# Ten weight slabs cast from device memory to device memory in scan 0, three in scan 1, instead of stored from the ring

## The chip, the cores and the metric

One Trainium2 chip, all 8 cores, each with its own program and data. The time is that of the slowest core, in device microseconds (us). "Memory" below is device memory (HBM); every core keeps its weights and its scratch there.

## What is computed

One layer of a hybrid decoder for a prompt group (8 sequences of 2048 tokens, one per core) and a sample group (128 single tokens, 16 per core), with the same weights. Cut to what matters:

```python
sc_b, sc_c, sc_x, z, xbc, dt_raw, q, gates = split(rmsnorm(x) @ w_in)
y_a = (sc_b * conv3(sc_c * sc_x)) @ w_sc_out
y_b = group_rmsnorm(ssd_scan(conv4(xbc), dt) * silu(z)) @ w_ssm_out
y_c = attention(q, mem_k, mem_v) @ w_attn_o
x = x + (g_a * y_a + g_b * y_b + g_c * y_c) @ w_merge_o
x = x + (silu(rmsnorm(x) @ w_gate) * (rmsnorm(x) @ w_up)) @ w_down
```

The weights are float32 in memory and are used as bfloat16.

## The kernel before

A core works through its 2048 prompt tokens in four tiles (t = 0 to 3) of 512 tokens. In each tile the stages are: the xbc projection and its convolution; the scan (16 steps, with the projections z, q, A and the sc-out and attention-out blocks OA as filler for TensorE); then the stages behind the scan: OB (8 blocks of ssm-out with its gate), m (merge), gu (gate and up, 11 slabs), d (down, 6 slabs). Sample work is strewn in between.

**The ring.** All weights come in 55 slabs per tile, plus 4 for the memory keys and values, 224 loads in all (`LOADS`). A slab is [128 partitions, up to 4096] bf16, so 1 MiB (A and OB 0.75 MiB, four of the d slabs 0.875 MiB). It goes to slot i % 3 of a ring of three buffers `WR`. When TensorE comes to the first step that uses slab i (`first_slabs`), slab i + 2 is loaded into the slot that slab i - 1 has left.

**Two kinds of load.** A load from the f32 pack `wpk` must cast, so POOL issues it (`cast_load`, L1922 to L1931) on its own queue q0. A load from the bf16 scratch `wsc` is a plain copy that SP issues (`load_slab`, L2080 to L2086) on queue q1. Which it is, `from_f32` says (L82). A copy gets into `wsc` by `store_slab` (L2075 to L2078): SP waits until the slab has landed in its slot and stores it from there. `STORE_AT` (L79) names the tile in which a slab is stored: tile 0 for every second slab (27 of them), tile 1 for the others of the groups xb, z, q, A and OA (14), and never (NT) for the others of OB, m, gu and d (14), which are cast anew in each tile. That makes 115 cast loads, 109 plain loads and 41 stores.

**Order and waits.** Every engine walks the same list `ORDER` and issues its own share in that order. `cast_load(i)` waits on POOL until TensorE has finished slab i - 3 (`SLAB_DONE`) and until a store out of that slot has landed (`w_st`). `load_slab(i)` waits on SP for the store of its own copy, for TensorE, and for the slot's store. SP's other transfers (x_prompt, norm rows, results, sample scratch) are in the same in-order queue. In the scan POOL computes at the steps "prep" (L1966), "decay" (L1976), "S3" (L1982, L1984) and "YO" (L1995); the "prep" steps, 16 in a tile, are spread over the scan.

TensorE's lines: L739 the projections xbc, q, A, the gates, gate and up, L831 z, L969 the OA blocks, L986 ssm-out (OB), L996 merge (m), L1035 down (d), L796 dt of the next tile, L744 the sample's share of a slab, L1142 and L1148 the sample's state work in tiles 1 and 2.

Of the kernel before, what the change touches and what calls it, by code (L numbers as in the profile page):

```python
# [15 lines left out]
NT = SEQ // T  # L16
# [3 lines left out]
NSLOT = 3  # L20
# [3 lines left out]
def slab_plan():  # L24


    plan = {}
    off = 0

    def put(name, parts):  # L30
        nonlocal off
        n = sum(kch * nc_ for _, _, kch, _, nc_ in parts)
        plan[name] = (off, n, parts)
        off += 128 * n
    for c in range(2):
        put(("mk", c), [("w_mem_k", 0, 8, c * 512, 512)])
    for c in range(2):
        put(("mv", c), [("w_mem_v", 0, 8, c * 512, 512)])
    put(("dt",), [("w_in", 0, 8, C_DT, 32)])
    for c in range(6):  # L40
        put(("xb", c), [("w_in", 0, 8, C_XBC + c * 512, 512)])
    for c in range(4):
        put(("z", c), [("w_in", 0, 8, C_Z + c * 512, 512)])
    for h in range(2):
        put(("q", h), [("w_in", 0, 8, C_Q + h * 512, 512)])
    for c in range(8):
        put(("A", c), [("w_in", 0, 8, C_SCC + c * 128, 128), ("w_in", 0, 8, C_SCX + c * 128, 128),
                       ("w_in", 0, 8, C_SCB + c * 128, 128)])
    for c in range(8):
        put(("OA", c), [("w_sc_out", 0, 8, c * 128, 128), ("w_in", 0, 8, C_G + c * 128, 128),  # L50
                        ("w_attn_o", 0, 8, c * 128, 128), ("w_in", 0, 8, C_G + 2048 + c * 128, 128)])
    for c in range(8):
        put(("OB", c), [("w_ssm_out", 0, 16, c * 128, 128), ("w_in", 0, 8, C_G + 1024 + c * 128, 128)])
    for c in range(2):
        put(("m", c), [("w_merge_o", 0, 8, c * 512, 512)])
    for f in range(11):
        put(("gu", f), [("w_ffn_gate", 0, 8, f * 256, 256), ("w_ffn_up", 0, 8, f * 256, 256)])
    for c in range(2):
        for q, (k0, kn) in enumerate(DSPLIT):
            put(("d", c, q), [("w_ffn_down", k0 * 128, kn, c * 512, 512)])  # L60
    return plan, off
# [3 lines left out]
PLAN, WTOT = slab_plan()  # L65
TILE_SLABS = [k for k in PLAN if k[0] not in ("mk", "mv", "dt")]
_q = TILE_SLABS.index(("q", 0))
TILE_SLABS[_q:_q + 10] = [("q", 0), ("q", 1)] + [("A", c) for c in range(8)]
MEM_SLABS = [k for k in PLAN if k[0] in ("mk", "mv")]
# [3 lines left out]
LOADS = [(t, k) for t in range(NT) for k in (LATER_SLABS if t else TILE_SLABS)]  # L73
for _n, _k in enumerate((("mk", 0), ("mk", 1), ("mv", 0), ("mv", 1))):
    LOADS.insert(2 + 2 * _n, ("mem", _k))
LOAD_NO = {k: i for i, k in enumerate(LOADS)}

NCAST = len(MEM_SLABS) + len(TILE_SLABS)
STORE_AT = {k: 0 if n % 2 else 1 if k[0] in ("xb", "z", "q", "A", "OA") else NT for n, k in enumerate(TILE_SLABS)}  # L79


def from_f32(i):  # L82


    return i < NCAST or LOADS[i][0] <= STORE_AT[LOADS[i][1]]

# [350 lines left out]
def build():  # L439
    nc = bass.Bass("TRN2", target_bir_lowering=False)  # L440

    def din(name, shape):
        return nc.dram_tensor(name, list(shape), F32, kind="ExternalInput").ap()
# [6 lines left out]
    wpk = din("wpk", [WTOT])  # L450
    wsc = nc.dram_tensor("wsc", [WTOT], BF16, kind="Internal").ap()
# [30 lines left out]
    def S(name):  # L482
        if name not in sems:
            sems[name] = E(nc.semaphore(name))
        return sems[name]

    def sb(name, shape, dt=F32):
        return E(nc.sbuf_tensor(name, list(shape), dt))
# [37 lines left out]
    xb = [sb("xb%d" % i, [128, 3 + T], BF16) for i in range(2)]  # L526
# [138 lines left out]
    def loaded(i):  # L665


        sem = ("w_cl%d" if from_f32(i) else "w_ld%d") % (i % NSLOT)
        return S(sem), 16 * sum(1 for k in range(i % NSLOT, i + 1, NSLOT) if from_f32(k) == from_f32(i))
# [1248 lines left out]
    def pool_program(eng):  # L1918
# [3 lines left out]
        def cast_load(i):  # L1922
# [7 lines left out]
            src = bass.AP(tensor=wpk.tensor, offset=off, ap=[[n, 128], [1, n]])  # L1930
            eng.dma_start(out=WR[i % NSLOT][:, 0:n], in_=src).then_inc(loaded(i)[0], 16)  # L1931

        def load_kv(u):

            if u < NSB:
                out, src = KV[u % 3], ckT[u]
            else:
                out, src = Vs[u % 3], cv_in[u - NSB].rearrange("(m p) c -> p m c", p=128)
            eng.dma_start(out=out, in_=src).then_inc(S("kv_ld%d" % (u % 3)), 16)
# [4 lines left out]
        off, n, _ = PLAN[("dt",)]  # L1944
# [7 lines left out]
        for step in ORDER:  # L1952
            kind = step[0]
            for slab in first_slabs(step):
                i = LOAD_NO[slab] + NSLOT - 1
                if i < len(LOADS) and from_f32(i):
                    cast_load(i)
            if kind == "prep":
                _, t, p = step
                n = t * 16 + p  # L1960
                g, j = divmod(p, 4)
                pool.wait_ge(S("dsd"), t + 1)
                pool.wait_ge(S("xT_a"), (t + 1) * 10)
                pool.wait_ge(S("xT_d"), (t + 1) * 10)
# [3 lines left out]
            elif kind == "decay":  # L1968
                _, t, p = step
                n = t * 16 + p  # L1970
# [6 lines left out]
            elif kind == "S3":  # L1977
                _, t, p = step
                n = t * 16 + p
                i = n % 2  # L1980
# [4 lines left out]
            elif kind == "YO":  # L1985
                _, t, p = step
                n = t * 16 + p
# [9 lines left out]
            elif kind == "s_kv":  # L1997
                t = step[1]
                pool.wait_ge(S("fin"), 4 * t)
                for u in range(2):  # L2000
                    load_kv(NSB * (t - 1) + u)
            elif kind in ("s_k", "s_v") and step[2] + 2 < NSB:
                u = NSB * (step[1] - 1) + step[2]
                pool.wait_ge(S("s_kv"), u)
                load_kv(u + 2)
            elif kind == "s_w" and step[2] == 0:
                t = step[1]
# [5 lines left out]
            elif kind == "s_w":  # L2013
                t = step[1]
# [29 lines left out]
    def stored(i, slot):  # L2044

        return sum(1 for k in range(i + 1) if LOADS[k][0] == STORE_AT.get(LOADS[k][1], -1) and k % NSLOT == slot)

    def sp_program(eng):
        sp = Eng(eng)
# [21 lines left out]
        def scratch(name):  # L2071
            off, n, _ = PLAN[name]
            return bass.AP(tensor=wsc.tensor, offset=off, ap=[[n, 128], [1, n]])

        def store_slab(i):  # L2075
            name = LOADS[i][1]
            sp.wait_ge(*loaded(i))
            eng.dma_start(out=scratch(name), in_=WR[i % NSLOT][:, 0:PLAN[name][1]]).then_inc(S("w_st%d" % (i % NSLOT)), 16)  # L2078

        def load_slab(i):  # L2080
            name = LOADS[i][1]
            first = LOAD_NO[(STORE_AT[name], name)]
            sp.wait_ge(S("w_st%d" % (first % NSLOT)), 16 * stored(first, first % NSLOT))
            sp.wait_ge(*SLAB_DONE[i - NSLOT])
            sp.wait_ge(S("w_st%d" % (i % NSLOT)), 16 * stored(i - NSLOT, i % NSLOT))
            eng.dma_start(out=WR[i % NSLOT][:, 0:PLAN[name][1]], in_=scratch(name)).then_inc(loaded(i)[0], 16)  # L2086
# [15 lines left out]
        for step in ORDER:  # L2102
            kind = step[0]
            for slab in first_slabs(step):
                i = LOAD_NO[slab]
                if slab[0] == STORE_AT.get(slab[1], -1):
                    store_slab(i)
                if i + NSLOT - 1 < len(LOADS) and not from_f32(i + NSLOT - 1):
                    load_slab(i + NSLOT - 1)
            if kind == "gate" and step[2:] == (1, 2):  # L2110
                t = step[1]
                k = NRM_USES.index(("ffn", t))
# [4 lines left out]
            if kind == "mg" and step[2:] == (0, 0):  # L2117
                t = step[1]
# [8 lines left out]
            elif kind in ("mk", "mv"):  # L2127
                _, cbk, mc = step
                n = cbk * 2 + mc
                k = n + 4 * (kind == "mv")  # L2130
                sp.wait_ge(S("mem_cp"), k + 1)
                out = pmk if kind == "mk" else pmv
                eng.dma_start(out=out[mc * 128:(mc + 1) * 128, cbk * 512:(cbk + 1) * 512], in_=mem_stage(k)).then_inc(S("yo%d" % (k % 2)), 16)
            elif kind == "fin":
                _, t, j = step
# [25 lines left out]
            elif kind == "ldx":  # L2161
                _, t, last = step
# [13 lines left out]
            elif kind == "s_w" and step[2] == 0:  # L2176
                t = step[1]
# [48 lines left out]
    @block.gpsimd  # L2226
    def _(eng):
        pool_program(eng)
# [86 lines left out]
```

## Time and profile before

| | |
|---|---|
| median of 3 runs | 2018.63 us (2017.82 to 2019.33) |
| the profiled execution | 2030.3 us, span 2028.7 us on core 1, the slowest |
| spans of the eight cores | 2000.6 to 2028.7 us |
| TensorE matmul busy | 92% of the span |
| VectorE, ScalarE, GpSimd busy | 49%, 44%, 21% |
| transfers | 348.97 MB landed, 172 GB/s in the mean |
| cast loads WR<-wpk of 1 MiB | 73, median 12.2 us from issue to landing |
| plain loads WR<-wsc of 1 MiB | 71, median 6.5 us |
| stores wsc<-WR of 1 MiB | 27, median 10.7 us |

How to read it: a matmul's record is longer than its share of the time, because matmuls overlap in the pipeline; 512 columns take 0.213 us at 2.4 GHz, the clock's upper level, and twice that at 1.2 GHz. The granted clock is given as a share of full speed. A wait "A <- DMA B" is idle time of the engine ahead of A that ended when transfer B landed. The transfer share is the mean of the 16 transfer engines. Tile 0 from its first ssm-out matmul to the first matmul of tile 1 is 354 to 582 us of the span; the same stages are 852.5 to 1059.1 us in tile 1 and 1333.8 to 1534.8 us in tile 2. Scan 0 is 130 to 354 us.

### The profile page before, as it was taken

To read this page: it belongs to the slowest core of one execution; us is meant where nothing else is said; L and a number is where in the kernel's file an instruction comes from. 1 tells how busy PE (TensorE), PEld (TensorE's weight loads), DVE (VectorE), ACT (ScalarE), POOL (GpSimd) and SP (SyncE) were. 2 spreads that over 40 slices of the span, in tenths; PEclk is the share of its full clock that TensorE was granted. 3 is DMA by queue.
4 is the path that set the end of the run, shared out by engine and by line. 5 is a ranking of instruction groups with operands and counts; after the bars stand their busy time and mean duration, and the time that the engine had idled before them with its cause. 6 is when DMAs were issued, how large, how long until landed. Compare 5 with 4: busy or idle time off the path is not lost.

```text
span 2028.7 us, 37209 instructions; the slowest of 8 cores (2000.6 to 2028.7 us)
## 1 busy us (share of the span) xinstructions
PE 1864.9 (92%) x12258; PEld 933.5 (46%) x12258; DVE 985.1 (49%) x2208; ACT 901.7 (44%) x2042; POOL 429.8 (21%) x570
## 2 busy tenths in 40 slices
PE   4999989878889999988999999998999999999998
PEld 2544544343444554434444454444444445554543
DVE  4347786132234787523425488724334468743212
ACT  4445664023245666313517576513425567532211
POOL 0013342000000443203310144302221063310000
PEclk9999999989999999999999999999999999999999
DMA  8687668999879787988975455587985333265453
GB/s 190 113 193 160 135 139 187 187 215 186 183 183 219 176 199 172 222 222 214 258 195 181 123 143 141 146 219 197 248 220 209 117 106 109 91 183 145 117 135 100
DMA packets 63178, 348.97 MB, mean 172 GB/s; under 512 B 7136, under 2 KB 8800, under 8 KB 36864
## 3 DMA queue, kind: packets, MB, share of 16 engines
q0 software_dynamic: 27968, 161.30, 43.7%
q1 hardware_dynamic: 35024, 185.29, 26.6%
q8 instruction: 105, 1.72, 0.3%
q14 instruction: 81, 0.66, 0.1%
HBM read 405.18 MB, written 69.56 MB: 234 GB/s over the span
## 4 chain that ended last, share of the span: by engine, by line
PE 70%; DMA 15%; DVE 5%; issue 5%; ACT 4%; POOL 0%; DVEq 0%; ACTq 0%; SPq 0%; POOLq 0%
PE ps L739 35%; DMA WR<-wpk 10%; PE ps L1035 5%; PE ps L969 5%; PE ps L831 4%; PE ps L986 4%; DMA wsc<-WR 3%; PE ps L813 3%; PE ps L744 1%; PE ps L858 1%; PE ps L856 1%; PE ps L996 1%; PE ps L909 1%; ACT yb L1227 1%; DMA YN<-x_prompt 1%
## 5 line engine op out<-in xcount | busy, mean ns | idle before, releaser
L739 PE MATMUL ps<-G,WR 128*128 128x512 bf16 (+1 forms) x4160 | 938.4, 376 | 44.2 <-DMA WR<-wpk 35.8
L739 PEld LDWEIGHTS ps<-G,WR 128*128 128x128 bf16 x4160 | 398.4, 99 | 461.1 <-issue 84.7
L1931 POOL DMA_DIRECT2D WR<-wpk x115 | 63.7, 554 | 851.5 <-PE ps L744 244.4
L1520 DVE SCALAR_TENSOR_TENSOR sA<-sA,ps 128x512 f32<-128x512 f32 x96 | 66.0, 687 | 238.8 <-PE ps L986 148.8
L1514 DVE TENSOR_TENSOR HB<-sA,ps 128x512 bf16<-128x512 f32 x88 | 60.1, 687 | 246.1 <-PE ps L739 186.5
L1320 ACT ACTIVATE Ltt<-ps,nbi 128x128 bf16<-128x128 f32 x512 | 146.5, 375 | 53.3 <-PE ps L858 52.7
L1035 PE MATMUL ps<-WR,HB 128*128 128x512 bf16 x704 | 157.2, 384 | 10.7 <-DMA WR<-wpk 6.7
L1429 ACT ACTIVATE sA<-ps 128x512 f32<-128x512 f32 x88 | 52.1, 597 | 184.9 <-PE ps L739 184.7
L969 PE MATMUL ps<-G,WR 128*128 128x512 bf16 x512 | 120.9, 379 | 5.2 <-DVE G L1754 4.6
L831 PE MATMUL ps<-WR,G 128*128 128x512 bf16 x512 | 119.4, 383 | 3.1 <-DVE PTt L1514 3.1
L986 PE MATMUL ps<-YN,WR 128*128 128x512 bf16 x512 | 117.7, 383 | 0.0
L1035 PEld LDWEIGHTS ps<-WR,HB 128*128 128x128 bf16 x704 | 68.6, 99 | 97.2 <-issue 19.1
L813 PE MATMUL ps<-xb,dg 128*128 128x512 bf16 x384 | 99.5, 382 | 2.1 <-DVE dg L1517 1.3
L1195 ACT ACTIVATE G<-ps 128x512 bf16<-128x512 f32 (+2 forms) x69 | 47.8, 712 | 107.0 <-PE ps L766 76.0
L1514 DVE TENSOR_TENSOR X<-X,ps 128x512 f32<-128x512 f32 x32 | 21.9, 686 | 133.5 <-PE ps L1035 133.5
L1966 POOL TENSOR_TENSOR xddt<-HB,dsd 128x512 bf16<-128x512 bf16 x64 | 67.5, 1054 | 82.9 <-DVE Btok L1626 74.3
L1195 ACT ACTIVATE xb<-ps 128x512 bf16<-128x512 f32 x96 | 57.6, 600 | 59.8 <-PE ps L739 59.6
L1415 ACT ACTIVATE sA<-ps 128x512 f32<-128x512 f32 x64 | 38.2, 597 | 103.0 <-PE ps L739 82.5
L1616 DVE COPY histB<-xb 128x3 bf16<-128x3 bf16 x96 | 19.7, 205 | 130.4 <-ACT xb L1195 128.4
L1422 ACT ACTIVATE sA<-ps 128x512 f32<-128x512 f32 x32 | 19.1, 597 | 137.1 <-PE ps L739 137.1
L986 PEld LDWEIGHTS ps<-YN,WR 128*128 128x128 bf16 x512 | 50.8, 99 | 62.9 <-issue 4.5
L1982 POOL TENSOR_TENSOR gst<-gst,eps 128x1 f32<-128x1 f32 x64 | 13.5, 211 | 312.2 <-ACT ynbt L1334 312.2
(258 smaller groups left out, 2812.8 us busy)
## 6 DMA issues: line engine op xcount, KB each, us to landing
WR<-wpk POOLq DMA_DIRECT2D x73, 1024.0 KB, 12.2
WR<-wsc SPq DMA_DIRECT2D x71, 1024.0 KB, 6.5
wsc<-WR SPq DMA_DIRECT2D x27, 1024.0 KB, 10.7
WR<-wpk POOLq DMA_DIRECT2D x32, 768.0 KB, 9.2
WR<-wsc SPq DMA_DIRECT2D x32, 768.0 KB, 5.5
G<-st_ssmT POOLq DMA_DIRECT2D x12, 1024.0 KB, 13.2
sssmT<-G POOLq DMA_DIRECT2D x12, 1024.0 KB, 10.3
wsc<-WR SPq DMA_DIRECT2D x12, 768.0 KB, 5.6
```

Of the source, the lines that this page charges most:

```text
L739: ins = pe.eng.matmul(bank[:, t0:t0 + cn], w3[:, k, c0:c0 + 128], G1[:, k, t0:t0 + cn], start=k == 0, stop=k == 7)
L813: ins = pe.eng.matmul(bank[:, :], dg[n % 2][:, k, :], xb[n % 2][:, k:k + T], start=k == 0, stop=k == 3)
L831: ins = pe.eng.matmul(bank[:, :], G1[:, k, j * 128:(j + 1) * 128], w3[:, k, :], start=k == 0, stop=k == 7)
L969: ins = pe.eng.matmul(bank[:, :], w3[:, k, :], src[:, k, :], start=k == 0, stop=k == 7)
L986: ins = pe.eng.matmul(bank[:, :], w3[:, k, :], YN[:, k, :], start=k == 0, stop=k == 15)
L1035: ins = pe.eng.matmul(banks[j][:, :], hT_v[:, k0 + k, j * 128:(j + 1) * 128], w3[:, k, :], start=k0 + k == 0, stop=k0 + k == 21)
L1195: return act.eng.activation(out=out, in_=in_, func=AF.Copy, scale=scale)
L1320: ins = act.eng.activation(out=Lt[n % 3][:, hh, :], in_=BANK[step][:, hh * 128:(hh + 1) * 128], func=AF.Exp, bias=nbi[:, h0 + hh:h0 + hh + 1])
L1514: return dve.eng.tensor_tensor(out=out, in0=in0, in1=in1, op=op)
L1520: return dve.eng.scalar_tensor_tensor(out=out, in0=in0, scalar=scalar, in1=in1, op0=op0, op1=op1)
L1931: eng.dma_start(out=WR[i % NSLOT][:, 0:n], in_=src).then_inc(loaded(i)[0], 16)
L1966: eng.tensor_tensor(out=xdd[n % 2].rearrange(h8, h=8), in0=xs_v[:, j, g * 512:(g + 1) * 512].rearrange(h8, h=8), in1=fap(dsd4[:, j, g * 8: ...
```

## The change

`STORE_AT` keeps only slabs of xb, z, q, A and OA, 14 stored in tile 0 and 14 in tile 1. The 13 odd slabs of the groups behind the scan, which were stored out of the ring in tile 0, are cast by a new transfer `convert`, f32 `wpk` to bf16 `wsc`, without going through SBUF: ten (4 OB, 1 m, 5 gu) at the first ten "prep" steps of scan 0, three (d) at the first three of scan 1. POOL issues each ahead of the waits of that step. The ten are then loaded plain by SP in every tile, tile 0 included; the three d slabs are still cast in tile 0 and loaded plain from tile 1 on. In numbers: 105 cast loads, 119 plain loads, 28 stores and 13 converts. SP waits for all converts of a scan (`w_cv0`, `w_cv1`) before the first load that needs one.

```diff
-NCAST = len(MEM_SLABS) + len(TILE_SLABS)
-STORE_AT = {k: 0 if n % 2 else 1 if k[0] in ("xb", "z", "q", "A", "OA") else NT for n, k in enumerate(TILE_SLABS)}
+STORE_AT = {k: 0 if n % 2 else 1 for n, k in enumerate(TILE_SLABS) if k[0] in ("xb", "z", "q", "A", "OA")}
+CONVERT = {0: [k for n, k in enumerate(TILE_SLABS) if n % 2 and k[0] in ("OB", "m", "gu")],
+           1: [k for n, k in enumerate(TILE_SLABS) if n % 2 and k[0] == "d"]}
+PLAIN_FROM = {k: t + 1 for k, t in STORE_AT.items()}
+PLAIN_FROM.update({k: t for t in CONVERT for k in CONVERT[t]})
...
-    return i < NCAST or LOADS[i][0] <= STORE_AT[LOADS[i][1]]
+    t, name = LOADS[i]
+    return t == "mem" or t < PLAIN_FROM.get(name, NT)
...
+        def convert(name):
+            off, n, _ = PLAN[name]
+            rows = [[n, 128], [1, n]]
+            eng.dma_start(out=bass.AP(tensor=wsc.tensor, offset=off, ap=rows), in_=bass.AP(tensor=wpk.tensor, offset=off, ap=rows)).then_inc(S("w_cv%d" % PLAIN_FROM[name]), 16)
...
                 g, j = divmod(p, 4)
+                if p < len(CONVERT.get(t, [])):
+                    convert(CONVERT[t][p])
                 pool.wait_ge(S("dsd"), t + 1)
...
-            first = LOAD_NO[(STORE_AT[name], name)]
-            sp.wait_ge(S("w_st%d" % (first % NSLOT)), 16 * stored(first, first % NSLOT))
+            if name in STORE_AT:
+                first = LOAD_NO[(STORE_AT[name], name)]
+                sp.wait_ge(S("w_st%d" % (first % NSLOT)), 16 * stored(first, first % NSLOT))
+            else:
+                sp.wait_ge(S("w_cv%d" % PLAIN_FROM[name]), 16 * len(CONVERT[PLAIN_FROM[name]]))
```

## Rows read from the trace of the kernel before

A row of windows has the window, its length, then for TensorE (PE), its weight loads (PEld), VectorE (DVE), ScalarE (ACT) and GpSimd (POOL) busy us with the number of instructions, the granted clock, the transfer engines' busy share, and GB/s. A row of lines gives the line, engine and operation, names, shapes and count, then busy us and mean ns of one, then idle time before them. A row of the timeline gives start, us, engine, line, operation and the idle time before.

**Rows 1.** the page's chain of the whole span, shares by line
```profile
PE ps L739 35%; DMA WR<-wpk 10%; PE ps L1035 5%; PE ps L969 5%; PE ps L831 4%; PE ps L986 4%; DMA wsc<-WR 3%; PE ps L813 3%; PE ps L744 1%; PE ps L858 1%; PE ps L856 1%; PE ps L996 1%; PE ps L909 1%; ACT yb L1227 1%; DMA YN<-x_prompt 1%
```

**Rows 2.** the chain in 354:582 us, shares by line
```profile
by line: DMA WR<-wpk 51.4%; DMA wsc<-WR 19.4%; PE ps L739 16.0%; PE ps L986 4.6%; PE ps L1035 4.0%; PE ps L996 3.1%; issue 2.6%; DVE sCt L1520 0.6%; ACT L1199 0.6%; ACT yb L1227 0.5%; DVE X L1520 0.3%; PE ps L766 0.3%; ACT nst L1199 0.1%; A
```

**Rows 3.** waits in 354:582: TensorE, then POOL (us, times, longest)
```profile
PE ps L739 <- DMA WR<-wpk: 22.0, 8, 5.5
PE ps L996 <- DMA WR<-wpk: 8.1, 2, 4.6
PE ps L1035 <- DMA WR<-wpk: 4.8, 3, 3.0
...
POOL WR L1931 <- DMA wsc<-WR: 119.7, 11, 16.9
```

**Rows 4.** windows: the stages behind the scan in tiles 0, 1, 2
```profile
354.00:582.00 228.00, 189.24 (x892) 87.33 (x890) 48.38 (x65) 47.23 (x76) 13.19 (x25) 0.92 0.93 194
852.50:1059.10 206.60, 189.63 (x1000) 88.30 (x998) 68.61 (x98) 57.15 (x84) 45.87 (x58) 0.97 0.86 225
1333.80:1534.80 201.00, 188.40 (x995) 87.86 (x994) 65.43 (x94) 56.23 (x81) 46.96 (x58) 0.97 0.89 229
```

**Rows 5.** TensorE's lines in tile 0, in tile 2; tile 2's slab waits
```profile
L996 PE MATMUL ps<-WR,HB 128*128 128x512 bf16 x64 | 17.2, 430 | 8.1 <-DMA WR<-wpk 8.1
...
L996 PE MATMUL ps<-WR,HB 128*128 128x512 bf16 x64 | 14.5, 379 | 2.1 <-DVE HB L1514 1.8 <-DMA WR<-wsc 0.3
L1142 PE MATMUL ps<-BT,E 32*128 32x512 bf16 x24 | 8.7, 382 | 0.6 <-DVE HB L1514 0.5
L1148 PE MATMUL ps<-sB,Btok 128*128 128x1 bf16 x48 | 1.6, 163 | 0.2 <-ACT Btok L1195 0.2
...
PE ps L739 <- DMA WR<-wpk: 5.2, 2, 2.7
...
PE ps L739 <- DMA WR<-wsc: 0.8, 1, 0.8
```

**Rows 6.** windows: the first part of scan 0
```profile
130.00:178.00 48.00, 42.93 (x343) 22.25 (x342) 32.43 (x68) 25.70 (x53) 8.89 (x10) 0.96 0.83 182
178.00:250.00 72.00, 69.61 (x642) 39.15 (x641) 52.73 (x111) 49.48 (x147) 32.43 (x44) 1.00 0.69 148
```

**Rows 7.** queues in 354:582: packets, MB, share of the 16 engines
```profile
q0 software_dynamic: 3838, 25.65, 70.6%
q1 hardware_dynamic: 3389, 18.36, 22.5%
```

**Rows 8.** POOL in scan 0: all preps (L1966), then two cast loads
```profile
L1966 POOL TENSOR_TENSOR xddt<-HB,dsd x16: 1033/1054/1057, 134.5 to 312.8; 128x512 bf16<-128x512 bf16 x16
...
248.91 0.62 POOL L1931 DMA_DIRECT2D WR<-wpk  x1 [1.39 <-PE ps L744]
...
266.72 0.61 POOL L1931 DMA_DIRECT2D WR<-wpk  x1 [2.64 <-PE ps L744]
```

**Rows 9.** transfers issued in 178:250: count, KB, median us to landing
```profile
WR<-wpk POOLq DMA_DIRECT2D x8, 768.0 KB, 8.7
```

**Rows 10.** scan 1: a window, then one load of POOL, one of SP
```profile
642.00:702.00 60.00, 58.93 (x408) 30.20 (x407) 35.53 (x74) 37.78 (x96) 19.39 (x25) 1.00 0.83 200
...
662.11 0.53 POOL L1931 DMA_DIRECT2D WR<-wpk  x1 [13.65 <-PE ps L831]
...
677.77 15.18 SPq L2086 DMA_DIRECT2D WR<-wsc  x2
```

**Rows 11.** the page's queues and its memory total
```profile
q0 software_dynamic: 27968, 161.30, 43.7%
q1 hardware_dynamic: 35024, 185.29, 26.6%
HBM read 405.18 MB, written 69.56 MB: 234 GB/s over the span
```

**Rows 12.** whole span, issues: the one sizeable memory-to-memory transfer
```profile
sssmc<-st_sconv SPq DMA_DIRECT2D x1, 384.0 KB, 6.6
```

## The prediction, made before the changed kernel was run

> **What bounds the kernel now.** I read the chain that ended last first. Over the whole span TensorE's lines lead it, and of the transfers two stand out, "WR<-wpk" with 10% (f32 weights cast into a ring slot) and "wsc<-WR" with 3% (the store of the bf16 copy out of the slot) [rows 1]. So I looked for the stretch in which these two lie on the chain. It is tile 0 from its first ssm-out matmul (354 us) to the first matmul of tile 1 (582 us): there the chain is 51% cast loads and 19% stores [rows 2]. TensorE waits 22.0 + 8.1 + 4.8 = 34.9 us for cast slabs in it, and POOL, which must not reload a slot before its store has landed, stands 119.7 us behind stores, 11 times [rows 3]. The 16 transfer engines are 0.93 busy. The reader is to compare this with the same stages of tiles 1 and 2, where every second slab comes as bf16 from wsc and no copy is stored: 206.6 and 201.0 us instead of 228.0, though each does sample work that tile 0 hasn't [rows 4]. The scan of tile 0 (130 to 354 us) is the other place: no wait of TensorE for WR there, and the transfer engines 0.83 busy in 130:178 and 0.69 in 178:250 [rows 6].
>
> **What the change does to the stages behind scan 0.** Thirteen stores of OB, m, gu and d slabs go. Ten odd slabs of OB, m and gu come in tile 0 as a plain 1 MiB (or 0.75 MiB) load by SP; the six d slabs are still cast, but none is stored. For OB, m and gu that is exactly the mix of tile 2, so tile 2 is the control. Its 201.0 us hold 24 L1142 and 80 L1148 matmuls that tile 0 hasn't; 24 x 0.213 us (512 columns at 2.4 GHz; the 382 ns of the row overlap) = 5.1 us, and of the small ones 48 are busy for 1.6 us, so 80 for some 2.7 [rows 5]. I round the two to 7. That leaves 194 us, and **228 - 194 = 34 us gained**. Tile 1 as the control gives 206.6 - 7 = 199.6, so 28. The other end: tile 2 still waits 5.2 + 0.8 us for WR [rows 5] and shares the engines with 1 MiB state transfers that tile 0 has not, so 34 + 6 = 40. All six d slabs cast in tile 0, where the control casts three, speaks for the lower end. Bounds 28 to 40.
> Of the 34, 29 are waits (34.9 - 6.0) and 5 are matmuls that no longer run at the low clock after a wait: the granted clock of the stretch is 0.92 against 0.97 [rows 4], and L996 has a mean of 430 ns against 379 [rows 5]. So a microsecond of waiting for a slab costs 34/29 = 1.18 us. I use this factor below.
> SP gets the ten plain loads in its in-order queue. What it stands before there (the x_prompt loads behind the last ssm-out block, the norm rows) is the same in tile 2, so the control holds it. The new wait for the ten casts (w_cv0) comes with the load of OB slab 1, two slabs ahead of the ssm-out stage at 354 us; the last cast is issued near 242 us (below), so some 90 us cover it, and I price it at nothing. A store that SP issued ahead of its plain loads goes too. POOL's ten issues are 0.6 us each on an engine 32.4 us busy of 72 [rows 6]: nothing.
>
> **What the ten casts cost scan 0.** Cast n is issued ahead of "prep" n; the 16 preps (L1966) run from 134.5 to 312.8 us, one in 11.9 us [rows 8]. The first is due at 134, the last, 9, at 134.5 + 9 x 11.9 = 242; all ten fall in 130:250. Sizes: four of 0.75 MiB and six of 1 MiB, 9 MiB together.
> The price p of 1 MiB isn't in the trace: nothing there casts from device memory to device memory. The nearest row is the cast load, the same f32 read on the same POOL queue: in 354:582 q0 is 70.6% of 228 us for 25.65 MB, 6.28 us per MB or **6.6 us per MiB** [rows 7]. The low end is a read of 2 MiB at the price of plain traffic: q1 has 22.5% of 228 us for 18.36 MB, 2.9 us per MiB, so 5.9. The high end counts both sides, read as a cast load and write as a store: 6.6 + 2.9 = 9.5. I take 6.6, since a cast load also reads and writes at once.
> Idle transfer time: 48 x 0.17 = 8.2 us and 72 x 0.31 = 22.3 us [rows 6]. What may be late without a stall: the load issued at 248.91 is wanted when the slab before it is finished, which is when the load two further on goes out, 266.72 us, so 17.8 us later [rows 8]; a load of this size takes 8.7 us to land [rows 9]; slack 9.1 us. So the stall is 9p - 8.2 - 22.3 - 9.1 = **9p - 39.6**: 19.8 us at 6.6, 13.5 at 5.9, 45.9 at 9.5.
> A TensorE that is late for a slab finds its other inputs ready. It is idle 5.1 + 2.4 = 7.5 us in the two windows [rows 6]; I credit half, 3.7. (19.8 - 3.7) x 1.18 = **19 us lost**. The stores of the scan's own odd slabs share the engines and will land later, which is why I credit no more.
>
> **What the three casts cost scan 1.** d slabs of 0.875 MiB, 2.6 MiB x 6.6 = 17.3 us, issued ahead of the tile's first three preps. The engines are 0.83 busy in 642:702, so 10.2 us are free; the load issued at 662.11 is wanted at 677.77, when SP may reload the slot of the slab before it, 15.7 us later [rows 10]; it lands in 8.7 [rows 9], slack 7.0. 17.3 - 10.2 - 7.0 = **0**; at 9.5 per MiB it is 24.9 - 17.2 = 7.7 us. Their stores are gone from tile 0, which is in the 34; they are read 350 us later.
>
> **Sum.** -34 + 19 + 0 = -15 us. The profiled execution took 2030.3 us (span 2028.7), 0.6% above the median of 2018.63; the windows are its own, and I carry the difference over unscaled: 2030.3 - 15 = 2015, as a median **2004 us**.
>
> A rule that speaks against the change: the whole-kernel row shows 405.18 + 69.56 MB of device-memory traffic in 0.703 of 2028.7 us of queue time, 333 GB/s [rows 11]. The Trainium skill ("HBM Reference", Specifications) says that a core gets about 358 GB/s while the pair's other core streams too. A cast of 1 MiB moves 3.15 MB there, so 8.8 us by that rule, an estimate from the page; with it the stall formula gives 39.6 us instead of 19.8. Whether the bound is that traffic or the engines' reading the trace leaves open, since a cast load (2.1 MB in 6.6 us, 318 GB/s) fits both.
>
> **Rivals.**
> (A) The forecast, 0.42: p between 5.9 and 7.5. At 7.5: 27.9 - 3.7 = 24.2, x 1.18 = 28.6; at 5.9: 11.6. So 34 - 28.6 = 5 to 34 - 11.6 = 22 us gained, 1996 to 2013; with the 28 and 40 of the gain, 1990 to 2019.
> (B) Slower, 0.27: device-memory traffic is the bound. By the row, 3.15 MB at 333 GB/s are 9.4 us, the same as both sides added [rows 11]. The stall is 45.9 + 7.7 - 7.5 (all of the idle time credited) = 46, x 1.18 = 54, less 34: +20, **2039 us**. It decides from where the stall eats the gain: (9p - 39.6 - 3.7) x 1.18 = 34 at p = 8.0. For it: all eight cores are in scan 0 together. Against it: POOL's order paces the casts, as a late scan issues them later.
> (C) The casts hide, 0.20: the idle slivers between transfers take more than the mean shares allow, and no WR wait shows in scan 0. Then the gain stands alone: 28 to 40, **1985 us**. For it: scan 0 has not one WR wait, and a load lands in half its lead. Against it: 59 us of work go into 30.5 us of idle time.
> (D) The gain is not there, 0.11: with the stores gone, the cast slabs alone are late in tile 0 (the fast loads of SP only push the next cast on), and less than half, 15 us, comes back: -15 + 19 = +4, **2023 us**. Against it: tiles 1 and 2.
>
> **How the numbers follow.** About 0.2%, 4 us, can be told from no change. Faster: nearly all of A (0.40) and C (0.20) = 0.60. Within 0.2%: the upper edge of A, the low edges of B and D = 0.10. Slower: B mostly, D, 0.30. The range 1984 to 2034 takes in A with its bounds, C, D and the lower part of B (p up to about 9.1); left out are B's upper part and C's lower, 2 in 10.
>
> **What would show it.** Tile 0 from its first L986 to the next L796: 194 us if the control is right, over 205 for D. POOL's waits for "wsc<-WR" in it: 119.7 us before, under 20 after. Scan 0: new TensorE waits for WR between 190 and 280 us, some 16 us in sum, the stage about 19 us longer than 224; over 34 us for B, under 5 for C. Landing of the casts: q0's time per MB in 178:250 stays at 6 us if A's price holds, read with the casts' bytes, and nears 9 for B. Scan 1: no new WR wait. Wrong altogether would be a cast that runs on few of the 16 engines: then POOL's queue stands for tens of us per cast; the one copy of some size from memory to memory that the kernel has, 384 KB, lands in 6.6 us, which speaks against it [rows 12].

## The result and the profile after

The changed kernel is slower by 1.4%: ratio to the kernel before 1.0142, with a 95% interval of 1.011 to 1.0174. Its undisturbed runs took 2046.7 and 2051.7 us against a median of 2018.2; in two others the cores of one die ran at a lower clock, and they are left out of the ratio. The forecast was 2004 us, range 1984 to 2034. The profiled execution took 2051.7 us (span 2050.2 on core 2), and 2030.3 before.

Where it went shows best in a table by stage. Each stage runs from the first matmul of one kind to the first of the next (z of tile 0, then OB or dt of each tile); the numbers are means over the eight cores of the profiled executions, and the spread over the cores is 2 to 13 us, the 13 for the stages behind scan 0 before.

| stage, us | before | after | difference |
|---|---|---|---|
| scan 0 (first z to first ssm-out) | 212.3 | 262.7 | +50.4 |
| OB, m, gu, d of tile 0 | 222.5 | 180.4 | -42.1 |
| xbc stage and scan 1 | 271.3 | 288.8 | +17.5 |
| OB to d of tile 1 | 201.3 | 201.2 | 0 |
| xbc stage and scan 2; OB to d of tile 2 | 275.2; 197.8 | 274.9; 197.9 | 0 |
| xbc stage and scan 3 | 274.2 | 274.4 | 0 |

The sum is +26 us, and the mean span of the eight cores grew by 25. So the change shows in three stages alone. The gain in the stages behind scan 0 was somewhat larger than forecast, and the cost in the scans much larger.

The windows of the changed kernel, core 2 (columns as in [rows 4] and [rows 6]): both parts of scan 0, the stages behind it, the first window of scan 1.

```profile
130.00:178.00 48.00, 44.00 (x354) 23.22 (x353) 29.92 (x67) 25.79 (x55) 12.45 (x17) 0.96 0.97 175
178.00:250.00 72.00, 45.64 (x383) 24.14 (x381) 27.98 (x57) 29.02 (x85) 20.90 (x30) 0.82 0.98 164
405.00:583.00 178.00, 172.18 (x893) 83.78 (x892) 48.46 (x66) 47.24 (x76) 8.48 (x16) 1.00 0.79 178
640.00:702.00 62.00, 45.54 (x300) 22.68 (x298) 21.32 (x54) 28.13 (x65) 14.76 (x19) 0.92 1.00 172
```

Against [rows 6] the transfer engines go from 0.83 and 0.69 to 0.97 and 0.98, and TensorE from 69.6 to 45.6 us busy in the 72 us, at a mean granted clock of 0.82 instead of 1.00. Against [rows 4] the stages behind the scan run at clock 1.00 with the engines at 0.79. Scan 1's first window is full, 1.00 where [rows 10] had 0.83.

TensorE's waits of the changed kernel in 100:370, and behind the scan in 405:583 (us, times, longest):

```profile
PE ps L743 <- DMA WR<-wpk: 25.8, 8, 6.2
PE ps L896 <- ACT ynbt L1199: 11.1, 2, 8.8
PE ps L748 <- ACT G L1199: 7.1, 1, 7.1
...
PE ps L743 <- DMA WR<-wpk: 0.2, 1, 0.2
```

The 34.9 us of [rows 3] are 0.2. In the scan there are now 25.8 us of waits for slabs, and 18 more for work of the scan and the sample that was itself late. ScalarE shows where one of these comes from: its copy at 199.33 us waited for the store of the sample's conv state (columns: start, us, engine, line, operation, idle before).

```profile
199.33 0.60 ACT L1199 ACTIVATE G<-ps 128x512 bf16<-128x512 f32 x1 [15.40 <-DMA sssmc<-X]
```

That store holds 192 KB; before, it landed in 8 us at most, now in 32. Not only slabs land late. Transfers issued in 178:250 of the changed kernel (queues: packets, MB, share; then count, KB, median us to landing):

```profile
q0 software_dynamic: 953, 8.26, 84.1%
q1 hardware_dynamic: 843, 3.49, 13.3%
...
wsc<-wpk POOLq DMA_DIRECT2D x4, 1024.0 KB, 27.5
WR<-wpk POOLq DMA_DIRECT2D x5, 768.0 KB, 22.7
```

A slab that landed in 8.7 us [rows 9] takes 22.7, beyond the 17.8 us in which it is wanted. q0 needs 0.841 x 72 / 8.26 = 7.3 us per MB there. In scan 1 the chain is a ladder of three transfers in a row (start, us, what):

```profile
640.97 12.69 DMA WR<-wpk
653.71 28.91 DMA wsc<-WR
682.69 19.71 DMA WR<-wsc
```

These are a cast load, the store of a slab out of the ring, and a plain load that SP could issue only behind it: 61 us from the first issue to the last landing.

The page's queues and memory total after, beside [rows 11]:

```profile
q0 software_dynamic: 27152, 164.18, 45.0%
q1 hardware_dynamic: 34592, 182.41, 25.8%
HBM read 420.39 MB, written 69.56 MB: 239 GB/s over the span
```

q0 has 816 packets fewer: 10 cast loads of 144 less are 1440, so the 13 casts made 624, 48 each. This led to runs 5 and 6 below.

### The profile page after: what moved, and what is told of

Same layout as the page of the kernel before. It is cut to its first block, busy times and chain, and to the rows that moved or that the text cites. A ratio compares the mean times of both kernels' runs of the same rounds, so it can differ in the third digit from the quotient of the medians.

```text
span 2050.2 us, 37185 instructions; the slowest of 8 cores (2031.5 to 2050.2 us)
## 1 busy us (share of the span) xinstructions
PE 1864.5 (91%) x12258; PEld 935.5 (46%) x12258; DVE 979.8 (48%) x2208; ACT 901.2 (44%) x2042; POOL 430.0 (21%) x573
## 3 DMA queue, kind: packets, MB, share of 16 engines
q1 hardware_dynamic: 34592, 182.41, 25.8%
HBM read 420.39 MB, written 69.56 MB: 239 GB/s over the span
## 4 chain that ended last, share of the span: by engine, by line
PE 69%; DMA 18%; issue 5%; ACT 4%; DVE 4%; POOL 1%; DVEq 0%; ACTq 0%; SPq 0%; POOLq 0%
PE ps L743 33%; DMA WR<-wpk 9%; PE ps L1039 7%; DMA wsc<-WR 6%; PE ps L973 5%; PE ps L990 4%; PE ps L835 3%; PE ps L817 3%; PE ps L1000 2%; DMA WR<-wsc 1%; PE ps L748 1%; PE ps L862 1%; ACT yb L1231 1%; PE ps L860 1%; DMA YN<-x_prompt 1%
## 5 line engine op out<-in xcount | busy, mean ns | idle before, releaser
L1935 POOL DMA_DIRECT2D WR<-wpk x105 | 58.6, 558 | 867.5 <-PE ps L748 215.7
L1433 ACT ACTIVATE sA<-ps 128x512 f32<-128x512 f32 x88 | 52.1, 596 | 170.2 <-PE ps L743 170.0
L1199 ACT ACTIVATE ostg<-ps 128x512 f32<-128x512 f32 x68 | 40.8, 601 | 103.6 <-PE ps L743 97.6
L1419 ACT ACTIVATE sA<-ps 128x512 f32<-128x512 f32 x64 | 38.2, 597 | 105.1 <-PE ps L743 84.6
L1518 DVE TENSOR_TENSOR MCt<-Ltt,MCt 128x512 bf16<-128x512 bf16 x128 | 73.3, 572 | 19.8 <-ACT Ltt L1324 19.6
## 6 DMA issues: line engine op xcount, KB each, us to landing
wsc<-WR SPq DMA_DIRECT2D x20, 1024.0 KB, 10.7
G<-st_ssmT POOLq DMA_DIRECT2D x12, 1024.0 KB, 12.5
```

The costliest lines, as they stand in the source:

```text
L1199: return act.eng.activation(out=out, in_=in_, func=AF.Copy, scale=scale)
L1518: return dve.eng.tensor_tensor(out=out, in0=in0, in1=in1, op=op)
```

## The experiments

Unless a ratio is given, a run's times are from one profiled execution, read by stages as above (means over the eight cores). Runs are numbered in order.

**1. The casts alone.** The kernel before with the 13 casts added, into a scratch nobody reads.

```diff
+            eng.dma_start(out=bass.AP(tensor=wsx.tensor, offset=off, ap=rows), in_=bass.AP(tensor=wpk.tensor, offset=off, ap=rows)).then_inc(S("w_cv"), 16)
...
+                if p < len(CONVERT.get(t, [])):
+                    convert(CONVERT[t][p])
```

> The kernel before with the 13 memory-to-memory casts added at the same steps, into a scratch of their own that nobody reads; all stores and loads stay. Theory 1 (the casts' own transfer time is the whole cost of the scans): scan 0, 212 us before from its first z matmul to its first ssm-out matmul, grows as in the changed kernel to about 263, scan 1 from 270 to about 289, the stages behind scan 0 stay at 226; whole 2018 + 51 + 19 = 2085 to 2090 us. Rival 2 (the cost comes from what the change makes SP do: plain loads in its in-order queue and their new waits): both scans stay within 5 us of before, whole about 2020 to 2025 us.

Measured: scan 0 262.3, behind it 217.2, xbc and scan 1 289.8, whole 2088.4 us (before beside it 2019.8). Both scans are as in the changed kernel, though no load of SP and no wait ahead of one has changed. The transfers themselves are the cost; rival 2 is out. The stages behind the scan, with all their stores, take 217 us here and not 222.5, which bears on the size of the gain (below).

**2. Everything but the casts.**

```diff
-                if p < len(CONVERT.get(t, [])):
-                    convert(CONVERT[t][p])
...
+            if name not in STORE_AT:
+                off = PLAN[("z", 1)][0]
...
-                sp.wait_ge(S("w_cv%d" % PLAIN_FROM[name]), 16 * len(CONVERT[PLAIN_FROM[name]]))
+                first = LOAD_NO[(0, ("z", 1))]
+                sp.wait_ge(S("w_st%d" % (first % NSLOT)), 16 * stored(first, first % NSLOT))
```

> The changed kernel with the 13 casts left out; the slabs they would have made are read from the stored copy of z slab 1 instead, so the weights used are other ones (part of the computation is changed), all other transfers are the same. Theory 1: both scans return to 212 and 270 us, the stages behind scan 0 keep the 180 us of the changed kernel, whole 2018 - 46 = 1972 us. Rival 2: the scans stay long, 263 and 289 us, whole about 2045 us.

Measured: scan 0 212.1, behind it 181.2, xbc and scan 1 272.9, whole 1986.5 us. The gain stands by itself, 33 us on the whole where 46 were expected. By stages the two effects add: 50 us of cost as in run 1, 41 of gain here, 50 and 42 in the changed kernel.

**3. Ten casts, none in scan 1.**

```diff
-STORE_AT = {k: 0 if n % 2 else 1 for n, k in enumerate(TILE_SLABS) if k[0] in ("xb", "z", "q", "A", "OA")}
+STORE_AT = {k: 0 if n % 2 else 1 for n, k in enumerate(TILE_SLABS) if k[0] in ("xb", "z", "q", "A", "OA") or k[0] == "d" and n % 2}
...
-           1: [k for n, k in enumerate(TILE_SLABS) if n % 2 and k[0] == "d"]}
```

> The changed kernel with the three d slabs stored out of the ring in tile 0 again, so that scan 1 has no casts. Theory 1: scan 1 returns to 270 us (minus 19), the stages behind scan 0 grow by 0 to 6 us for the three stores, whole 2047 - 16 = 2031 us. Rival 2: scan 1's long wait was for a plain load behind SP's queue and stays, whole 2045 us.

Measured: xbc and scan 1 270.9, behind scan 0 181.2, whole 2033.6 us. The three casts cost scan 1 its 17 us and gained nothing: with the other ten stores gone, the three d stores add under 1 us to the stages behind the scan.

**4. The price, in short batches at the end.**

```diff
+            for k in range(1 if r in (4, 5) else 3):
...
+                if r % 2:
+                    dst = bass.AP(tensor=wsc.tensor, offset=o, ap=[[sz, 128], [1, sz]])
+                else:
+                    dst = HB[:, k * 4096:k * 4096 + 4096]
+                eng.dma_start(out=dst, in_=src).then_inc(S("tlb"), 16)
+                n += 16
+            pool.wait_ge(S("tlb"), n)
```

> The kernel before with eight batches of transfers behind its end, when nothing else runs on the core: three casts of 1 MiB into SBUF, three from memory to memory, each again with one 1 MiB store by SP beside it, then one of each kind alone, then the two batches with a store again. The price that the prediction took (6.6 us per MiB for both kinds): all batches of three last 20 to 22 us. Rival B of the prediction (read and write added, 9.4 us): three to memory last 28 to 31 us against 20 to 22 for three to SBUF. For the store beside them, theory 1 (fair turns packet by packet) gives 8 to 13 us in both kinds; a store that takes over 18 us beside memory-to-memory casts alone would show that these hold a transfer engine for longer than their bytes explain.

Measured on core 6: three casts into SBUF 25.6 us from issue to the next batch, three to memory 24.6; one alone 10.5 and 9.5. The store beside them was through in 4 to 7 us, being issued first, and says nothing. I read equal prices out of it, 7.5 us by the slope, and looked for another cause. That was wrong, as run 14 shows, and the other cores of run 4 show it already. Core 7, POOL's issues (start, us, ..., idle before):

```profile
1994.04 1.59 POOL L2057 DMA_DIRECT2D HB<-wpk  x3 [33.30 <-DMA y_prompt<-X]
2012.46 1.50 POOL L2057 DMA_DIRECT2D wsc<-wpk  x3 [16.83 <-DMA HB<-wpk]
2035.97 0.57 POOL L2057 DMA_DIRECT2D HB<-wpk  x1 [22.01 <-DMA wsc<-wpk]
```

Here three into SBUF take 18.4 us and three to memory 23.5. The four cores that came to the batches first (0, 2, 5, 7) took 18.1 to 19.2 and 23.5 to 25.7 us; the four that came up to 27 us later took 23.5 to 26.6 and 24.6 to 26.4. The first batch of a late core ran while others were at their casts to memory. The batches were about as long as the lag between cores (the third began at 2036 us on core 7, 2064 on core 1, 2071 on core 6), so kinds were mixed, and core 6 alone could not tell the prices apart.

**5 and 6. Short packets.** In run 14 each transfer has 16 packets under 512 bytes, which I take for its completion; the 48 are then 16 of these and 32 of data, so 64 KB of f32 each, where a cast load has 128 of 16 KB. If the engines take turns by packet, a joined packet holds stores off four times as long; that was the theory. Stepping over 16 rows keeps neighbours apart; run 6 has l = n // 4 and 32 for 8 as well.

```diff
-            rows = [[n, 128], [1, n]]
+            l = n // 1
+            rows = [[l, 16], [16 * l, 8], [1, l]]
```

> The changed kernel; only the order of the rows within a memory-to-memory cast differs (every 16th row, so that neighbours can't be joined). Same bytes, same steps. The trace of the changed kernel counts 48 packets of q0 per such cast against 144 per cast load, so 32 data packets of 64 KB of f32 against 128 of 16 KB. Theory 3 (a joined packet holds its transfer engine four times as long, and the stores and plain loads, which take turns with it packet by packet, land in 20 to 29 us instead of 4 to 10; POOL then stands behind the store with the scan's work queued behind it): scan 0 drops from 263 to 230 to 242 us, the bandwidth's own share by the prediction's formula at the 7.5 us per MiB measured at the end of the kernel; scan 1 from 289 to 271 to 277; stores in scan 0 land in under 13 us; whole about 2010 to 2020 us. Rival 4 (bandwidth alone): nothing changes, scan 0 263, scan 1 289, whole 2047 us.

> As the run with short rows, with rows of a quarter of the length, 512 packets per cast with 4 KB of f32. Theory 3: turns with the stores are still fairer, scan 0 at or below that of the short rows, unless the per-packet cost of four times as many packets shows, then up to 10 us above. Rival 4: as the changed kernel, 263 and 289 us.

The page of run 5 has 28400 packets of q0, 13 x 96 more than the changed kernel, as it must be with 144 for each cast in place of 48:

```profile
q0 software_dynamic: 28400, 164.18, 44.6%
```

Measured: scan 0 263.3 and 270.2, xbc and scan 1 287.6 and 289.1, whole 2049.4 and 2052.9 us in run 5, 2055.9 in run 6. Theory 3 falls. Quarter rows are 7 us worse in scan 0, a difference within that run's spread of 11 us between cores.

**7 and 8. Spread, and fewer.** Short rows; in 7 ten casts at preps 0, 1, 3, 4, 6, 7, 9, 10, 12, 13 and three at 2, 6, 10 of scan 1; in 8 the five gu slabs alone at 1, 4, 7, 10, 13, the others stored as before.

```diff
+CONVERT_AT = {0: [1, 4, 7, 10, 13]}
...
-                if p < len(CONVERT.get(t, [])):
-                    convert(CONVERT[t][p])
+                if p in CONVERT_AT.get(t, []):
+                    convert(CONVERT[t][CONVERT_AT[t].index(p)])
```

> Short rows, and the ten casts at preps 0 to 13 of scan 0 instead of 0 to 9, the three at preps 2, 6, 10 of scan 1. Theory 1 for the remaining cost (casts of 9 MiB at 7.5 us find 30 us of idle transfer time in 120 us, and more if they are given more of the scan): 168 us with about 43 us idle, so scan 0 some 10 us shorter than with short rows alone, 222 to 232 us, scan 1 at 271 to 273; whole 1995 to 2010 us. If the place doesn't matter, the same time as with short rows alone.

> Short rows, only the five gu slabs cast in scan 0, at preps 1, 4, 7, 10, 13; OB, m and d slabs stored out of the ring in tile 0 as in the kernel before. Theory 1: 5 MiB at 7.5 are 37 us in 168 us with 43 idle, so scan 0 stays within 5 us of 212; the stages behind it gain about 5/13 to half of the 42 us, 16 to 21, to 202 to 206 us; whole about 2000 us. If the cost per cast is fixed, scan 0 is 225 us or more and the whole as before, 2018 us.

Measured: 7 has scan 0 248.3 (222 to 232 expected), scan 1's stage 272.5, ratio 0.9989 (0.9972 to 1.0006). 8 has scan 0 216.9, behind it 201.8, both as expected, ratio 0.994 (0.9911 to 0.9968), some 10 us above the 2000 expected. Scan 1's three casts cost 17 us when they come at its first three preps and 1 us when at the third, seventh and eleventh; whether their place or their distance decides is not separated. In scan 0 five casts cost 4.6 us and ten spread nearly as wide 36. Before, over the whole scan (130:354 us) the transfer engines are 0.75 busy, so 56 us are idle. At the price of run 14 below, 9.4 us per MiB, the five casts ask for 47 us and the ten for 85. The steep part of the cost lies beyond the idle time.

**9. Slots not held by stores.** In the changed kernel POOL stood 60.4 us behind stores in scan 0 (10.7 before), with the scan's own POOL steps behind it in order. Here the eleven stores of the scan's slabs are replaced by copies of the same size that don't touch the ring; the weights that the later tiles read in their place are other ones.

```diff
+                elif slab[0] == 0 and slab[1] in UNHELD:
...
+                    sp.wait_ge(*loaded(i))
+                    n = PLAN[slab[1]][1]
+                    eng.dma_start(out=bass.AP(tensor=wsx.tensor, offset=PLAN[slab[1]][0], ap=[[n, 128], [1, n]]),
+                                  in_=bass.AP(tensor=wsc.tensor, offset=PLAN[("xb", 1)][0], ap=[[n, 128], [1, n]])).then_inc(S("w_un"), 16)
```

> The changed kernel with the eleven stores of scan 0's own odd slabs (z, q, A, OA) replaced: SP issues at the same place a memory-to-memory copy of the same size that reads nothing from the ring, so no slot waits for it; the later tiles read the copy of gu slab 1 in their place (other weights, part of the computation is changed). Theory 5 (about half of scan 0's 50 us is not a want of transfer time but POOL standing in order behind a late store, with the scan's own POOL steps behind it): scan 0 falls from 263 to 235 to 248 us, POOL's waits for stores in it from 60 us to under 15, and the 11 us wait of TensorE for ynbt goes. Rival 4 (transfer time alone): the bytes stay about the same, scan 0 stays at 257 to 265 us.

POOL's waits for stores in 130:400, core 0 (us, times, longest):

```profile
POOL WR L1939 <- DMA wsc<-WR: 18.2, 1, 18.2
```

POOL's waits went as expected, from 56.7 us on that core, but scan 0 took 278.5 us, 16 longer. Theory 5 falls. What did change is that each of these copies reads device memory where a store reads SBUF: 430.87 MB read in place of 420.39, 10 MiB more. This reopened rival B of the prediction. By the slope of runs 12 and 13 below, 10 MiB would cost some 31 us; why it is 16 was not tested, but POOL's shorter waits may work the other way.

**10 and 11. Better versions.** Run 8 with casts in scan 1 as well, d at preps 2, 6, 10, or d and m at 1, 5, 9, 13.

```diff
+CONVERT = {0: [k for n, k in enumerate(TILE_SLABS) if n % 2 and k[0] in ('gu',)],
+           1: [k for n, k in enumerate(TILE_SLABS) if n % 2 and k[0] in ('d',)]}
+CONVERT_AT = {0: [1, 4, 7, 10, 13], 1: [2, 6, 10]}
```

> Five gu slabs cast in scan 0 at preps 1, 4, 7, 10, 13 and the three d slabs in scan 1 at preps 2, 6, 10; OB and m stored out of the ring in tile 0; short rows. From the runs so far: scan 0 217, the stages behind it 202 less some 3 us for each d store that goes, 193 to 197, scan 1 272 to 273; whole 2000 to 2008 us, 0.99 to 0.995 of before. If the d stores cost nothing there, 2010 us as with five alone.

> As the one before, with the m slab cast in scan 1 too, four casts at preps 1, 5, 9, 13. Theory 1: scan 1's transfer engines, 0.85 busy, take 3.6 MiB (27 us of 40 idle) with little loss, 273 to 276 us, and one store less ahead of the gu stage gives 3 to 4 us; within 3 us of the run before. If scan 1 turns at this dose as scan 0 did, 280 us and the whole 2010 us.

Measured: 10 has scan 0 217.3, behind it 201.8, xbc and scan 1 272.1, ratio 0.9953 (0.9925 to 0.998), no better than run 8. 11 has scan 1's stage at 281.2 us (273 to 276 expected), ratio 0.9982 (0.9967 to 0.9997). The d stores gave nothing behind scan 0 here either. Four casts in scan 1 cost 10 us where three, in other places, cost 1; at 9.4 us per MiB the four ask for 35 us.

**12 to 14. What a transfer is charged for.** 12 and 13 are run 1 with plain copies in place of the casts.

For each 1 MiB slab run 1 reads 2 MiB and writes 1, run 12 reads 2 and writes 2, run 13 reads 1 and writes 1. Run 14 is run 4 with batches of eight.

```diff
-    wsx = nc.dram_tensor("wsx", [WTOT], BF16, kind="Internal").ap()
+    wsx = nc.dram_tensor("wsx", [WTOT], F32, kind="Internal").ap()
...
-            rows = [[n, 128], [1, n]]
+            rows = [[n // 2, 128], [1, n // 2]]
```

The second pair of lines is run 13's alone.

> The kernel before with 13 transfers added as in the run with the casts added, but plain copies f32 to f32: the same 2 MiB read, 2 MiB written instead of 1. Theory A' (what a transfer reads sets its time, 6 to 7.7 us as for a cast): scan 0 as with the casts added, 262 us, give or take 5. Rival B' (memory traffic, read and written together, at 333 GB/s, so 12.6 us per copy against 9.4 per cast): by the prediction's formula (9 x 12.6 - 39.6) x 1.18 = 87 us, scan 0 near 300 us.

> The same with plain copies of half the size, 1 MiB read and 1 MiB written for each slab. Theory A': 3 us each, 27 us of work in 30 us of idle time and slack, scan 0 at 212 to 218 us. Rival B': 6.3 us each, (9 x 6.3 - 39.6) x 1.18 = 20 us, scan 0 at 228 to 236 us.

> The kernel before with five batches of eight transfers behind its end, one kind each, each batch waited for: casts of 1 MiB into SBUF, casts from memory to memory, f32 copies memory to memory (2 MiB), plain 1 MiB loads, plain 1 MiB stores. Long batches, so that the two cores of a pair overlap in kind. Theory A': both casts 52 to 62 us a batch, f32 copies the same to 10% more, loads and stores 24 to 30. Rival B': casts into SBUF 50 us or more, memory to memory 75 us, f32 copies 100 us, loads and stores 25 us.

| added to the kernel before, scan 0 | memory traffic | scan 0, us | over 212.3 |
|---|---|---|---|
| run 13, half copies | 18.9 MB | 234.9 | 22.6 |
| run 1, casts | 28.3 MB | 262.3 | 50.0 |
| run 12, f32 copies | 37.7 MB | 290.9 | 78.6 |

Every 9.4 MB of traffic adds 27 to 29 us, whether it is read (13 to 1) or written (1 to 12). That is 2.9 to 3.0 us of scan per MB. It is a slope of stage time, in which TensorE's waits and its lower clock are contained, and not yet the price of a transfer; run 14 measures that.

Run 14, core 0, POOL's issues of the batches of eight (start, us, ..., idle before):

```profile
1996.06 2.11 POOL L2073 DMA_DIRECT2D HB<-wpk  x4 [33.44 <-DMA y_prompt<-X]
...
2044.54 3.90 POOL L2073 DMA_DIRECT2D wsc<-wpk  x8 [43.53 <-DMA PTt<-wpk]
2113.36 4.03 POOL L2073 DMA_DIRECT2D wsx<-wpk  x8 [64.92 <-DMA wsc<-wpk]
2209.98 2.13 POOL L2073 DMA_DIRECT2D HB<-wsc  x4 [92.59 <-DMA wsx<-wpk]
```

48.5 us for eight casts into SBUF, 68.8 for eight to memory, 96.6 for eight f32 copies. Over the eight cores the means are 52.1, 74.9 and 93.5, so **6.5, 9.4 and 11.7 us each**. The ranges over the cores (47.4 to 56.7, 68.4 to 82.0, 90.5 to 96.6) don't meet. Counting reads and writes of device memory, the means are 322, 336 and 359 GB/s. Theory A' gave the last two 6.5 to 8.5 (52 to 62 us a batch, and 10% more); rival B' 9.4 and 12.5 (75 and 100). All three experiments say B'.

The plain loads behind them missed both expectations: 33.5 us a batch in the mean instead of 24 to 30. They took 37.5 to 40.4 us on cores 0, 2, 5 and 6, which began them while the others were still at their f32 copies, and 27.2 to 28.8 on the others. So the price depends on what other cores move at the same time, as a limit that cores share would have it. How much of the price lies in device memory and how much in the core's own transfer engines was not separated: on core 0 these were 0.95 to 0.98 busy in the first three batches.

The queue of run 14's core 0 in its first batch, 1996:2044, and its second, 2045:2113:

```profile
q0 software_dynamic: 1152, 8.39, 95.2%
...
q0 software_dynamic: 384, 8.39, 96.5%
```

The same 8.39 MB landed keep the engines busy for 45.7 us in the one and 65.6 in the other.

## Why the prediction was wrong

- **Which stretch bounds and what stores cost there: right, its size somewhat small.** 34 forecast (bounds 28 to 40), 42 measured on the mean of the cores. Five other profiles of the old store scheme (runs 1, 4, 12, 13, 14) have that stage at 216 to 219 us, where the one before has 222.5, so the gain is 36 to 42. The control was a little too slow: tile 2's stages carry 1 MiB state transfers and run at 0.97 of the clock with 6 us of slab waits; tile 0 without stores has 0.2 us of waits and the full clock. I had the waits in the upper bound, at 6 us.
- **The price of a cast from memory to memory: the step that failed.** "I take 6.6, since a cast load also reads and writes at once." It is 9.4 us per MiB (run 14): a cast load writes to SBUF, this cast to device memory, and the added write is paid for. The high end of the two bounds, 9.5, was the right one, and so was the whole-kernel row behind rival B, 333 GB/s of memory traffic [rows 11].
- **The stall formula comes near once the price is right.** (9 x 9.4 - 39.6) x 1.18 = 53 us, or 49 with the 3.7 us of TensorE's idle time that I credited; measured are 50.4. For run 12 it gives 77 with the 11.7 of run 14 (87 with the 12.6 I expected), measured 79. For run 13, with half of 11.7, it gives 15 (20 with the 6.3 I expected), measured 23. Three points within 8 us support it; the idle time, the slack and the factor 1.18 in it were not tested one by one. The break-even price of 8.0 is passed.
- **Scan 1: 0 forecast, 17.5 measured.** The prediction takes all three d slabs for 0.875 MiB; one of them, d (0, 0), is 1 MiB, so they are 2.75 MiB and not 2.6. At 9.4 that gives 25.9 - 17.2 = 8.7, x 1.18 = 10. The rest I read from the chain and did not test: a store of 28.9 us and a plain load of 19.7 behind it on the ladder, so the slack of one load, which I subtracted, was not free there. Run 7 shows that the same three casts, at preps 2, 6, 10, cost 1 us.
- **The rivals.** B forecast the sign and the mechanism; its time, 2039, falls 8 short of the 2047 that the ratio gives: scan 1 cost 8 us more and scan 0 5 more than it says, with the larger gain on the other side. C and D did not happen. A's chance of 0.42 against B's 0.27 was the misjudgement: two independent rows gave 9.4 and 9.5, one argument gave 6.6.
- **The new wait of SP, the queue order, POOL's issue cost: priced at nothing.** Run 1 has none of the new waits and costs the scans the same; run 2 has the new plain loads and costs them 0 and 2 us. POOL's issues are in run 1 and not measured alone, but runs 12 and 13 have as many and cost 79 and 23 us.
- **The signs to look for.** Tile 0 behind the scan: 180.4 us, forecast 194. Scan 0: 50 us longer, not 19, and over the 34 given for B. Scan 1: no new wait for a slab was forecast, and the ladder is one. POOL's waits for stores behind scan 0: 119.7 to none, as forecast. Slab waits in scan 0: 25.8 us, between the 16 of A and the 34 of B. q0's time per MB in 178:250: 7.3 us, between 6 and 9, since half of what q0 landed there are cast loads.
- The Trainium skill ("HBM Reference", Specifications) gives about 358 GB/s for a core while its neighbour streams. By an estimate from that figure a cast takes 8.8 us and the stall is 40 us, before the clock. Measured are 9.4 us and 336 GB/s, and 359 GB/s for the f32 copies (run 14). The runs agree with the page to some 6%, and it was the better guide than my nearest row.

## What to carry to other kernels

Charge a transfer with every byte that it moves in device memory, reads and writes together, when all cores are busy: a detour over memory that saves a store from SBUF writes as much as the store did (69.56 MB in both kernels) and adds reads, and here it moved the traffic into the scans. Reads grew by 15.2 MB: 9 MiB of slabs read back in tile 0, and three d slabs read a second time as f32, 5.5 MiB. Idle shares of transfer engines are a budget that can be summed against that price, over the stretch in which the transfers really fall: five casts, 47 us of work in 56 idle, cost 5 us, and ten, 85 us of work, cost 36 to 50. And when two ways of pricing agree on the high end, the argument for the low end needs a measurement: batches long enough for all cores to be in the same kind of transfer, read on every core.

## What the runs showed of the hardware

- Eight transfers of one kind on all eight cores: casts of 1 MiB into SBUF 6.5 us each, memory to memory 9.4, f32 copies of 2 MiB 11.7. In batches of three (run 4) the first two took 18.1 to 19.2 and 23.5 to 25.7 us on the four cores that came first, and 23.5 to 26.6 and 24.6 to 26.4 on the four that came later.
- Eight plain loads of 1 MiB took 27.2 to 28.8 us on four cores and 37.5 to 40.4 on the four that began while the others were still at f32 copies (run 14).
- A cast between two contiguous memory ranges went out in 32 data packets of 64 KB of f32, against 128 of 16 KB into SBUF. Cutting them back to 128 changed either scan by about 1 us; 512 cost 7 us in scan 0 (one execution each).
- With the transfer engines 0.97 to 1.00 busy, a 1 MiB store from SBUF took 28.9 us, and a 192 KB one held ScalarE for 15.4 us.
